# Packed key tiles in the neighbourhood and grouped attention of a two-layer diffusion backbone

**Profiler page.** The page is one execution under the profiler, slowest core; times in us unless marked ns, Lnnn a source line. Parts: engine busy times, 40 slices in busy tenths (PEclk is TensorE's granted clock), DMA queues, the critical chain, the costliest instruction groups (busy, mean ns, idle before and its releaser), DMA issues.

```text
span 2725.7 us, 42560 instructions; the slowest of 8 cores (2707.2 to 2725.7 us)
## 1 busy us (share of the span) xinstructions
PE 2327.8 (85%) x13080; PEld 1069.9 (39%) x13294; DVE 1017.0 (37%) x1674; ACT 1355.8 (50%) x1939; POOL 561.8 (21%) x629
## 2 busy tenths in 40 slices
PE   1566789989877669999999998777989877999999
PEld 1122233334322224654444443223555543444444
DVE  0546333442466622321212466444343442111111
ACT  1566679977866521221211587557988842010110
POOL 3434232200112361110102344230010152000000
PEclk9777899999998889999999999778999998999999
DMA  8231456403422298221106210462011149312010
GB/s 157 79 102 30 66 77 95 63 30 119 82 78 78 93 189 152 78 70 42 52 31 148 69 48 1 63 101 63 9 37 66 63 97 192 103 42 78 12 51 31
DMA packets 147314, 207.00 MB, mean 76 GB/s; under 512 B 11040, under 2 KB 96288, under 8 KB 147104
## 3 DMA queue, kind: packets, MB, share of 16 engines
q0 software_dynamic: 55440, 73.95, 18.3%
q1 hardware_dynamic: 91664, 130.32, 15.0%
HBM read 221.79 MB, written 54.00 MB: 101 GB/s over the span
## 4 chain that ended last, share of the span: by engine, by line
PE 70%; issue 8%; ACT 6%; DVE 6%; POOL 5%; DMA 4%; POOLq 0%; ACTq 0%; DVEq 0%; SPq 0%; another core or an unknown queue 0%
PE ps L940 23%; PE ps L966 10%; PE ps L851 9%; PE ps L885 7%; PE ps L874 4%; PE ps L815 3%; PE ps L715 3%; ACT arena L1064 3%; DMA arena<-h_n 3%; POOL arena L1587 2%; DVE arena L1319 2%; POOL arena L1564 2%; PE ps L718 2%; PE ps L692 2%; DVE arena L1318 1%
## 5 line engine op out<-in xcount | busy, mean ns | idle before, releaser
L1064 ACT ACTIVATE arena<-ps 128x1024 bf16<-128x1024 f32 (+5 forms) x856 | 745.6, 934 | 172.7 <-PE ps L851 168.1
L940 PE MATMUL ps<-arena 128*128 128x512 bf16 (+1 forms) x3112 | 650.5, 369 | 51.1 <-DMA arena<-h_n 42.9
L851 PE MATMUL ps<-arena 64*128 64x512 bf16 (+6 forms) x1712 | 393.8, 379 | 84.6 <-ACT arena L1064 69.5
L940 PEld LDWEIGHTS ps<-arena 128*128 128x128 bf16 x3168 | 310.5, 98 | 389.1 <-issue 55.8
L1164 ACT ACTIVATE arena<-ps 128x512 bf16<-128x512 f32 (+1 forms) x198 | 113.3, 573 | 618.1 <-PE ps L940 611.0
L1587 POOL TENSOR_SCALAR arena<-arena,mod 128x512 bf16<-128x512 f32 (+1 forms) x112 | 174.9, 1575 | 992.0 <-DVE arena L1423 991.8
L885 PE MATMUL ps<-arena 128*128 128x512 bf16 (+3 forms) x1088 | 317.5, 374 | 22.4 <-DVE arena L1403 6.6
L1514 DVE TENSOR_TENSOR arena<-ps,arena 128x512 bf16<-128x512 f32 (+1 forms) x198 | 130.8, 662 | 521.2 <-PE ps L940 476.5
L966 PE MATMUL ps<-arena 128*128 128x512 bf16 (+1 forms) x1383 | 285.1, 365 | 1.3
L1411 DVE SCALAR_TENSOR_TENSOR arena<-ps,mod,arena 128x512 f32<-128x512 f32 (+1 forms) x144 | 102.4, 720 | 374.7 <-PE ps L966 231.9
L851 PEld LDWEIGHTS ps<-arena 64*128 64x128 bf16 (+1 forms) x1712 | 106.9, 95 | 315.6 <-issue 276.8
(11 more groups left out here) (132 smaller groups left out, 2024.5 us busy)
## 6 DMA issues: line engine op xcount, KB each, us to landing
arena<-ada POOLq DMA_DIRECT2D x160, 128.0 KB, 5.9
arena<-xin SPq DMA_DIRECT2D x32, 512.0 KB, 3.8
h_n<-arena SPq DMA_DIRECT2D x16, 1024.0 KB, 6.3
arena<-h_n SPq DMA_DIRECT2D x16, 1024.0 KB, 6.5
x_mid<-arena SPq DMA_DIRECT2D x32, 512.0 KB, 2.8
arena<-x_mid SPq DMA_DIRECT2D x8, 2048.0 KB, 11.0
arena<-wd POOLq DMA_DIRECT2D x44, 256.0 KB, 63.3
arena<-wg POOLq DMA_DIRECT2D x48, 192.0 KB, 21.7
```

Source lines behind the costliest of these rows:

```text
L851: ins = e.matmul(pb[b + j][:, 0:hi - lo], lhs, rhs, start=True, stop=True)
L940: ins = e.matmul(pb[b][:, 0:N], m[w][gi][:, k, fo:fo + 128], h[:, k, 0:N], start=(k == 0), stop=(k == 7))
L1064: e.activation(m['PT'][PTS[key]][:, :, 0:hi - lo], pair[SLOT[key]][:, :, 0:hi - lo], AF.Exp, scale=96 ** -0.5 if kind == 'mla' else 0.125) ...
```

**Starting point.**

- three runs, us: 2729.77, 2746.72, 3018.31
- median: 2746.72 us
- the profiled execution: 2727.23 us
- its span on the slowest core (core 4): 2725.7 us
- spans of the 8 cores: 2707.2 to 2725.7 us
- busy on core 4: TensorE, ScalarE, VectorE, GpSimd: 2327.8, 1355.8, 1017.0, 561.8 us
- granted TensorE clock, mean of core 4: 0.934 of full

**Reference program.**

```python
# layer 0: 2-D neighbourhood attention, 8 heads of 64, each query reads 8 grid rows x 16 columns
s_nb  = einsum('bqhd,bqkhd->bhqk', qb, kg) * scale + bias_b
s_ctx = einsum('bqhd,bkhd->bhqk', qb, k_ctx) * scale
p = softmax(concatenate([s_nb, s_ctx]))
out = einsum('bhqk,bqkhd->bqhd', p[..., :n_nb], vg) + einsum('bhqk,bkhd->bqhd', p[..., n_nb:], v_ctx)
# layer 1: grouped attention, 8 query heads on 2 key heads, window of 128 to either side, a sink logit
s_band = where(|t - s_pos| <= 128, einsum('bnqhgd,bnkhd->bhgnqk', qb, kb) * scale, -inf)
p = softmax(concatenate([s_band, s_ctx, s_sink]))[..., :-1]
```

**Modification.**

`packs(kind, c)` takes the place of `units(kind, c)`. It puts latent tiles of neighbourhood and grouped attention into bins of at most 512 columns, the widest first, each into the first bin in which it fits. A step is then one bin. Its tiles lie beside each other in the same bank of each head, at column offsets `o`. One exponential serves the bin. The products, masks and values are as many as before, with offsets. Every tile before and after:

| | steps before | steps after | bins of two tiles (columns) |
|---|---|---|---|
| neighbourhood, chunk 0 | 8 | 7 | 384+64 |
| chunks 1, 2 | 10 | 7 | 448+64, 384+128, 320+192 |
| chunk 3 | 8 | 7 | 320+128 |
| chunk 4 | 2 | 2 | none |
| grouped, chunks 0, 3 | 7 | 5 | 384+128, 256+256 |
| chunks 1, 2 | 8 | 5 | 384+128 twice, 256+256 |

Over four groups each that is 32 steps fewer in A0b and 40 fewer in grouped attention. The reciprocals of the denominators move from step L + 4 to L + 5, and the multiplication from L + 5 to L + 6. The 48 unread products (`fil`) go. The work beside the steps moves to steps 5 to 8 of each group, and the `ada` blocks go two to a step. Latent and differential attention keep their steps.

```diff
+def packs(kind, c):
+    out, rest = [], []
+    for u in units(kind, c):
+        if kind in ('mla', 'dif') or c == 4 or u[0] >= 16:
+            out.append([u + (0,)])
+        else:
+            rest.append(u)
+    bins = []
+    for u in sorted(rest, key=lambda u: u[1] - u[2]):
+        w = u[2] - u[1]
+        to = [p for p in bins if width(p) + w <= 512]
+        if to:
+            to[0].append(u + (width(to[0]),))
+        else:
+            bins.append([u + (0,)])
+    return out + bins
+
+def width(p):
+    return sum(hi - lo for _, lo, hi, _, _ in p)
...
-                    where = {5: [0], 6: [2], nu: [1], nu + 1: [3]} if nu < 10 else {5: [0], 7: [2], 9: [1], 10: [3]}
+                    where = {5: [0], 6: [2], 7: [1], 8: [3]}
...
-                    where = {5: [i, i + 1], 6: [i + 2], 7: [i + 3], 8: [i + 4], 9: [i + 5]} if nu < 10 else {5 + j: [i + j] for j in range(6)}
+                    where = {5: [i, i + 1], 6: [i + 2, i + 3], 7: [i + 4], 8: [i + 5]}
...
-                where = {p: [('fil', n, p)] for p in range(5, nu + 2)}
                 if n >= 4 and n % 2 == 0:
-                    where.update({5 + j: [('ada',) + slabs[0] + (j,)] for j in range(4)})
+                    where = {5 + j: [('ada',) + slabs[0] + (i,) for i in (2 * j, 2 * j + 1)] for j in range(2)}
...
-                for j in range(2):
+                for j, (mk, lo, hi, _, o) in ((j, u) for j in range(2) for u in packs(kind, c)[i]):
...
-                    ins = e.matmul(pb[b + j][:, 0:hi - lo], lhs, rhs, start=True, stop=True)
+                    ins = e.matmul(pb[b + j][:, o:o + hi - lo], lhs, rhs, start=True, stop=True)
...
-                ins = e.matmul(pb[B + j][:, lo:hi], lhs, P[:, j, 0:hi - lo], start=(i == 0), stop=last)
+                for n, (mk, lo, hi, _, o) in enumerate(parts):
...
+                    ins = e.matmul(pb[B + j][:, lo:hi], lhs, P[:, j, o:o + hi - lo], start=(i == 0), stop=(last and n == len(parts) - 1))
...
-                    for g in late.get(k - 4, []):
+                    for g in late.get(k - 5, []):
                         if g[0] in ('na', 'gqa'):
                             denominators(st, g)
...
-                    for g in late.get(k - 5, []):
+                    for g in late.get(k - 6, []):
                         if g[0] not in ('dif', 'mla'):
                             group(st, g)
```

More of the change, by code:

```diff
@@ L339, in side_banks @@
         for x in side[k]:
-            key = x if x[0] in ('fil', 'trn') else x[:-1]
+            key = x if x[0] == 'trn' else x[:-1]
             if key in out:
                 continue
-            if x[0] == 'fil':
-                out[key] = pair + 1
-            elif st == 'A1' and (at[0] != 'att' or at[1] == 'dif'):
+            if st == 'A1' and (at[0] != 'att' or at[1] == 'dif'):
                 out[key] = 7 if at[0] == 'att' or x[0] == 'trn' else x[2]
@@ L639, in last_unit @@
     def last_unit(g):
[L640 removed]
+        return len(packs(g[0], g[1])) - 1
     def has_mask(s):
[L643 removed]
+        return s[0] == 'att' and s[1] in ('na', 'gqa') and any(len(u[3]) > 0 for u in packs(s[1], s[2])[s[4]])
     def prev_c(st, c, n=1):
@@ L868, in values @@
             if kind == 'dif':
+                mk = parts[0][0]
                 for r in range(8):
```

33 lines of the change are left out of this document (12 added, 21 removed).

**Effect.** New time over old: 0.9726, so faster.

The changed kernel takes 2658.72 us (median of 4 runs: 2642.75, 2647.15, 2670.28, 2677.97). The kernel before takes 2738.24 (median of the three runs above and one of 2728.15). The run of 3018.31 us was in a slow state, with one die's cores at a lower clock, and does not enter the ratio. The ratio is 0.9726, 95% interval 0.9657 to 0.9795: 2.7% faster. The forecast was 2664 us.

A forecast was written before the change was run, and what follows sets the result against it. Hand-overs between VectorE, ScalarE and TensorE, with no engine full, bound grouped and neighbourhood attention. Savings of 35 and 28 us, together 63, take the profiled 2727 to 2664 us; range 2635 to 2705.

The forecast's parts named there:

- Grouped attention, 35 us forecast: 16 groups: 2.6 us less each in chunks 1 and 2, 1.8 in chunks 0 and 3; low end 15, high 62.
- The clock assumption: Grouped attention: TensorE counted at half clock, 8.55 us a group; if full more often, ScalarE bounds at 6.3.
- Packed scores cost TensorE more: Packed score products overlap less between heads: 0.85 us a grouped group in chunks 1 and 2, 0.53 in 0 and 3.
- The check: TensorE's queue in grouped attention before the change, summed at half clock: 11.4 us a group against 11.1 in the trace.
- The later reciprocals: ScalarE's 2.10 us wait for copies shrinks to 0 to 0.3 at full clock; TensorE's 1.64 behind it goes.
- The mask wait: Grouped attention: TensorE's 1.27 us wait for the mask behind VectorE's copies falls to 0.6 a group.
- rival 1: The stall changes its place: VectorE's copies and masks still hold TensorE; 30 us gained, 2697 us; chance 0.27.
- Neighbourhood attention, 28 us forecast: Plain groups 15, norm groups 7.5, chunk 0 and chunk 3's plain groups 7, last group 1 lost; range 10 to 45.
- The term for the norm groups: Neighbourhood attention: about 17 us instead of 20.6; 3 less each for chunks 1 and 2, 1.5 for chunk 3.
- The plain groups: Neighbourhood attention, chunks 1 and 2: 13.99 us falls to 11.5, 2.5 less six times, 15 us.
- rival 2: The clock falls to half through grouped attention and into differential attention: 46 us gained, 2681 us; chance 0.10.
- Rival 3: Packed scores do not pipeline, some 1.5 us a packed step in 72 steps: slower, 2736 us; chance 0.05.

The follow-up runs named there:

- e5: Kernel before with only the reciprocals and multiplication one step later, tiles unpacked, unread products kept: 2675.48 us, ratio 0.9802; grouped attention 134 to 137 us.
- e1: The change with reciprocals and multiplication back at their old steps: 2691.06 us, ratio 0.9854; grouped attention 125 to 130 us.
- e6: The change with a packed step's products ordered tile by tile instead of head by head: ratio 0.9698; grouped attention 107 to 109 us.
- e8: Kernel before with late reciprocals and multiplication and no unread products, tiles unpacked: 2675.84 us, ratio 0.9763; grouped attention 132 to 135 us.
- e3: Kernel before with only its 48 unread products left out: ratio 0.9965; grouped attention 149 to 154 us.
- e2: The change with 40 unread products put back in grouped attention: ratio 0.9699; grouped attention 107 to 108 us.
- e9: The change with norm blocks one to a step, a chunk's first squares five steps later and masks ahead of copies: ratio 0.9818.
- e4: The change with neighbourhood attention's norm blocks one to a step over eight steps, not two over four: ratio 0.9756; neighbourhood attention 214 to 215 us.

**Why the prediction was right, and where its sum was not.**

The kernel got faster by the mechanism forecast, and 2664 lies 5 us from the median. But the two numbers agree partly by chance: on a core with its full clock the change took away 79.6 us and not 63, and the profiled execution's slowest core lost some 35 us to the 0.81 clock, which no part of the sum held. The two shortest runs, 2642.75 and 2647.15 us, are 17 to 21 below the forecast. Of the signs that it named for being right, the length of grouped attention (115 to 140 us) and the 8 to 9 us of its groups in chunks 1 and 2 were both missed on the fast side.

**Grouped attention, 35 us forecast, 55 measured on core 3 (54 on average): the mis-sized term.** It has four parts.

- *The clock assumption.* I counted TensorE's queue at half clock, 8.55 us a group in chunks 1 and 2. Measured are 6.6 and 6.9, at a granted clock of 0.94. The end that I gave for this case, 6.3 us a group bounded by ScalarE, was the right one. The clock rose from 0.76 to 0.90 without the unread products, as the waits went: e5, with only the waits shortened, has 0.86, and e1, with the waits back, 0.76 to 0.86.
- *Packed scores cost TensorE more:* 0.85 us a group at half clock. They cost nothing, as e6 and the rows under it show. This is the term of the sum that was wrong outright. The sum would have been 11 us nearer without this term (8 x 0.85 + 8 x 0.53).
- *What the packing itself is worth.* By my terms it only cost (the 0.85), and the unread products gave 2.1 us a group. It is the other way round: the packing is worth 27 us (e8 to the change), 25 without the late step (e3 to e1), and the unread products 8 us before and about 2 with the late step (e3, e8). I had priced a step by its exponential's fixed 0.10 to 0.17 us, and put at nothing the waits of TensorE and ScalarE for each other at each step, which make most of the 0.67 us measured.
- *The check was no check.* It counted five unread products in each group of chunks 1 and 2, where the program issues five and one in turn, three on average, and it left the `ada` blocks out of the kernel before. With both put right it gives 6.4 + 1.3 + 0.7 + 2.9 = 11.3 us, so the agreement with the measured 11.1 came by two errors that cancel.

**The later reciprocals.** The forecast had the wait go from 2.10 to 0 to 0.3 us, and the 1.64 behind it vanish. In the change it is 7.7 us in 13 waits, 0.6 each, 0.9 at most; just over the 0.5 that I gave as the mark. The late step is worth 25 us on the kernel before (e5), 18 to 21 on the packed one (e1). The sizes add: 161 - 25 - 2 - 27 = 107 us.

**The mask wait, forecast at 0.6 us a group, grew.** TensorE waits 20.7 us in 15 waits for masks, 1.4 us each and 1.3 a group, because two or three masks stand behind the copies now. Before it was 5.9 in 6, and 5.9 more in 9 waits of the unread products for the copies. That is rival 1, the stall that changes its place, but to where there is slack: TensorE waits and ScalarE works on, and in e2 this wait fell to 7.0 with no gain in time. e9 shows that the copies must not be the ones to wait instead.

**Neighbourhood attention, 28 us forecast, 27 measured.** By part (before from the windows of core 4, after from those of core 3): chunk 1, 10.5 forecast and 8.2 measured; chunk 2, 10.5 and 7.1; chunk 3 with the last group, 3.9 less 1 and 4.6; chunk 0, 4.8 and 5.7; the short groups of the context, nothing and 1.3. The term for the norm groups had the wrong sign. The stalled group of each chunk takes 18.2, 22.1 and 21.8 us, where 17 was forecast and where it took 16.2, 20.6 and 18.3 before, then the first of its chunk and now the second. GpSimd did run almost unbroken and the projection did wait for the last multiplication, as followed through, but it cost more than was thought. The plain groups made up for it, with more than the 2.5 us each of the sum. It gave each of them 24 projection products, where the program gives the groups of a chunk 16, 24, 24 and 8 (the last for the norm). In chunks 1 and 2 they take 9.0 to 10.1 us where TensorE has at most about half of the 24, and 11.6 to 13.0 in the other group with 24; 11.5 was forecast for all. So the sum was near by luck. e5 shows one thing that the sum did not know: 22 of the 27 come from the late step alone, on the kernel before.

**The clock, rival 2.** In the change the clock did not fall. In e3, without the unread products and with nothing else changed, it fell from 0.76 to 0.59 on core 3. The Trainium skill ("TensorE: Matmul & The Clock Gate", Part 1) has activity as what releases the clock, and e3 agrees. Yet the stage of e3 got 8.7 us shorter, so the clock there was not what the time hung on, and in the change the clock is higher with fewer waits (0.90) than it was with 48 products (0.76).

**Rival 3, scores that do not pipeline,** fell at once: 0.40 us a packed step at full clock, 0.61 at half, not 1.5.

**Other stages** were to stay within 3 us. On core 3 they moved by +2.3, +3.3, -3.2 and +0.5. Of the +3.3, 1.6 is the load behind GpSimd's last block, which comes later as forecast (1 us). Two of the four lie just over the 3 us that the prediction set for being wrong; on the mean of the eight cores they are +2.4 and -2.0. Differential attention began at a lower clock before: 0.83 in its first 5.7 us on core 3 and 0.79 in the next 8, where it is 1.00 now. Rival 2 had priced that road from one stage into the next. That this is the whole of the -3.2 is not shown, and for the rest no run shows a cause; between the cores of one execution these stages differ by 2 to 6 us.

**What to carry to other kernels.**

Where two engines pass steps to each other through two pairs of banks, the price of a step can be far above the fixed part of its instruction: here 0.67 us against 0.2. So fewer, fuller steps paid on an engine that was busy for 63% of the stage. Before anything larger, look at each instruction in an in-order queue that waits at every turn for another engine, and try it one step later: moving the reciprocals and the multiplication took 2.0% off this kernel. Then ask what is late next, since e4 halved the wait it aimed at and lost 13 us to the one behind it, and e9 lost some 46 in the two stages.

**What the runs showed of the hardware.**

- A pair of scores on two halves of the partitions overlaps whole, even when head 0's two products are both issued ahead of head 1's: four products of 384, 128, 384 and 128 columns take 0.40 us, two of 512 take 0.39. In the trace the two of 384 start 7 to 9 ns apart, and the two of 128 behind them.
- A lower clock need not cost time: e3 ran grouped attention at 0.59 and was 8.7 us shorter than at 0.76; e2 ran it at 0.94, and it was as long as at 0.90.
- A clock between the two levels, 0.81, held from 620 to 700 us on cores 0, 1, 4 and 5, while the four others were at 1.00 in the same stage. The Trainium skill ("TensorE: Matmul & The Clock Gate", Part 1) describes a limiter to 13/16 that takes a whole die. The level agrees, 0.81; in this execution it was cores 0 and 1 of one die and 4 and 5 of the other, and the measurement decides.
